# Attention kernel: a head's normalization in three parts behind different pairs, its logarithm two further on, and bias matmuls behind the logits of both blocks

### Which function is being tuned?

```python
def rms_norm(x, w):
    xf = x.astype(jnp.float32)
    y = xf * lax.rsqrt(jnp.mean(jnp.square(xf), -1, keepdims=True) + SUBLN_EPS) * w.astype(jnp.float32)
    return y.astype(x.dtype)
...
        bias = table[t5_bucket(kpos[None, :] - qpos[:, None])].transpose(2, 0, 1)
        logits = jnp.einsum('bqhmd,bkhmd->bhmqk', qb, kh).astype(jnp.float32) * (HEAD_DIM ** -0.5)
        p = jax.nn.softmax(logits + bias[None, :, None], axis=-1)
        w = p[:, :, 0] - lam * p[:, :, 1]
        return jnp.einsum('bhqk,bkhe->bqhe', w.astype(vh.dtype), vh)
...
    o = rms_norm(o, subln_w) * (1.0 - lambda_init)
```

### Which lines change?

- In the plan, a head's `dn` becomes three items: the first right behind the head's last pair, the second one pair later, the third two pairs later. `rs` comes four pairs behind the last one (one before), `db` five pairs behind (two before). An entry for pair p+1 is due as soon as pair p is finished.
- The scaled output half no longer goes through `OBr` but through a buffer of its own, `OBo`, because evictions can now stand between the parts.
- The bias matmuls of a pair of blocks become items of their own (`nb`), behind the logits of both blocks; this holds for differential and window pairs. A block without a bias matmul still signals ScalarE right behind its logits.

```diff
@@ products, at the last pair of a head
                 add('dc', **v)
-                add('dn', **v)
-                later.append((state['pair'] + 2, lambda: add('rs', **v)))
-                later.append((state['pair'] + 3, lambda: head_done(v)))
+                for part in range(3):
+                    later.append((state['pair'] + 1 + part, lambda part=part: add('dn', part=part, **v)))
+                later.append((state['pair'] + 5, lambda: add('rs', **v)))
+                later.append((state['pair'] + 6, lambda: head_done(v)))
...
     def emit(p, n):
         for it in p['items']:
             add('qk', kind=p['kind'], **it)
+        for it in p['items']:
+            add('nb', kind=p['kind'], **it)
         for it in p['items']:
             add('ex', kind=p['kind'], **it)
...
+        OBo = sb("OBo", [128, 512])
...
-                if near is not None:
-                    strip, c0, w = near
-                    for m in range(2):
-                        o = (slot * 2 + m) * 512 + c0
-                        ins = e.matmul(out=psA[:, o:o + w], lhsT=identb[:], rhs=strip, start=False, stop=True,
-                                       skip_group_check=True)
-                ins.then_inc(s_qk, T_.hit('qk', n, s))
+                if near is None:
+                    ins.then_inc(s_qk, T_.hit('qk', n, s))
...
+            def near_bias(n, a):
+
+                s = a['s']
+                slot = s % 2
+                if a['kind'] == 'w':
+                    window_bias(n, a, slot)
+                    return
+                col, near = unit_bias(a)
+                if near is not None:
+                    strip, c0, w = near
+                    for m in range(2):
+                        o = (slot * 2 + m) * 512 + c0
+                        ins = e.matmul(out=psA[:, o:o + w], lhsT=identb[:], rhs=strip, start=False, stop=True,
+                                       skip_group_check=True)
+                    ins.then_inc(s_qk, T_.hit('qk', n, s))
...
-                e.tensor_tensor(out=OBr[:, 0:512], in0=psC[:, 0:512], in1=gate_bc[:, c0:c0 + 512], op=ALU.mult).then_inc(
+                e.tensor_tensor(out=OBo[:], in0=psC[:, 0:512], in1=gate_bc[:, c0:c0 + 512], op=ALU.mult).then_inc(
...
             def normalize(n, a):
                 d = a['d']
+                if a['part'] == 0:
+                    first_map(n, d)
+                elif a['part'] == 1:
+                    second_map(n, d)
+                else:
+                    mine(e.tensor_tensor(out=OBr[:, 0:512], in0=OBf[:], in1=OBf[:], op=ALU.mult), n, ('s', d))
+                    q.wait_ge(s_dv, T_.at('dv', ('s', d)))
+                    e.reduce_sum(out=ssq[:], in_=dap(OBr, 0, [[1040, 128], [128, 4], [1, 128]]), axis=AXX).then_inc(
+                        s_sq, T_.hit('sq', n, d))
```

More of the change, by code:

```diff
@@ L1113, in window_logits, with window_bias @@
                                  start=(x == 0), stop=True, skip_group_check=True)
+            def near_bias(n, a):
[12 more added lines that the diff above has]
+                    ins.then_inc(s_qk, T_.hit('qk', n, s))
+            def window_bias(n, a, slot):
+                c = a['c']
+                keys = window_keys(a['T'], a['qb'])
                 for u in range(2):
@@ L1205, in pe_main @@
                     logits(n, a)
+                elif k == 'nb':
+                    near_bias(n, a)
                 elif k == 'pv':
@@ L1338, in output_half @@
                 q.wait_ge(s_xr[sl], 16 * (y // NFB + 1))
-                mine(e.scalar_tensor_tensor(out=Z[:, c0:c0 + 512], in0=Z[:, c0:c0 + 512], scalar=ALPHA, in1=OBr[:, 0:512],
+                mine(e.scalar_tensor_tensor(out=Z[:, c0:c0 + 512], in0=Z[:, c0:c0 + 512], scalar=ALPHA, in1=OBo[:],
                                             op0=ALU.mult, op1=ALU.add), n, (n, 'z'))
@@ L1377, in normalize, with first_map, second_map @@
                 d = a['d']
+                if a['part'] == 0:
[7 more added lines that the diff above has]
+                        s_sq, T_.hit('sq', n, d))
+            def first_map(n, d):
                 q.wait_ge(s_dc, T_.at('dc', d))
-                mine(e.reciprocal(out=rec[:, 0:8], in_=OBr[:, 128:1040:130]), n, (n, 'rec'))
-                q.wait_ge(s_dv, T_.at('dv', (n, 'rec')))
+                mine(e.reciprocal(out=rec[:, 0:8], in_=OBr[:, 128:1040:130]), n, ('rec', d))
+                q.wait_ge(s_dv, T_.at('dv', ('rec', d)))
                 mine(e.tensor_scalar(out=rec[:, 8:12], in0=rec[:, 4:8], scalar1=neglam[:, 0:1], scalar2=None, op0=ALU.mult),
-                     n, (n, 'neg'))
+                     n, ('neg', d))
                 for qb in range(4):
                     mine(e.tensor_scalar(out=OBf[:, qb * 128:(qb + 1) * 128], in0=OBr[:, qb * 130:qb * 130 + 128],
-                                         scalar1=rec[:, qb:qb + 1], scalar2=None, op0=ALU.mult), n, (n, 'o1', qb))
+                                         scalar1=rec[:, qb:qb + 1], scalar2=None, op0=ALU.mult), n, ('o1', d, qb))
+            def second_map(n, d):
                 for qb in range(4):
-                    q.wait_ge(s_dv, T_.at('dv', (n, 'o1', qb)))
+                    q.wait_ge(s_dv, T_.at('dv', ('o1', d, qb)))
                     o = (4 + qb) * 130
@@ L1391, in normalize @@
                                                  op0=ALU.mult, op1=ALU.add)
[L1392 to L1397, removed]
+                mine(ins, n, ('o', d))
+                q.wait_ge(s_dv, T_.at('dv', ('o', d)))
             for n, a in enumerate(plan):
```

### Where does the old version spend its time?

One profiled execution on the slowest core, in us unless ns is written; L12 is line 12 of the kernel. 1 busy time (PEld: TensorE's weight loads), 2 busy tenths in 40 slices (PEclk: granted clock), 3 DMA queues, 4 the chain that ended last, 5 costly groups with the idle time before them and its releaser, 6 DMA issues.

```text
span 3856.7 us, 73905 instructions; the slowest of 8 cores (3793.2 to 3856.7 us)
## 1 busy us (share of the span) xinstructions
PE 3050.2 (79%) x28440; PEld 1763.5 (46%) x28440; DVE 1102.7 (29%) x2593; ACT 2440.2 (63%) x2525; POOL 150.7 (4%) x224
## 2 busy tenths in 40 slices
PE   0924788688888888788888888888888888888875
PEld 0811344344444444444444444455545555555553
DVE  0201123243532434324333343231032113202213
ACT  0000165566657666576665766677987897799885
POOL 0122000000000000000000000000000000000000
PEclk9966899899999999999999999999999999999999
DMA  9999922933324324243142331221231222122211
GB/s 139 239 90 121 121 73 54 95 87 74 113 53 105 97 64 115 60 100 105 47 124 66 78 107 47 80 75 51 74 96 51 70 74 81 45 63 86 67 59 57
DMA packets 330455, 328.17 MB, mean 85 GB/s; under 512 B 236416, under 2 KB 240896, under 8 KB 328192
## 3 DMA queue, kind: packets, MB, share of 16 engines
q1 hardware_dynamic: 319408, 269.29, 30.1%
q0 software_dynamic: 10704, 54.14, 8.7%
HBM read 246.61 MB, written 76.23 MB: 84 GB/s over the span
## 4 chain that ended last, share of the span: by engine, by line
PE 41%; ACT 20%; issue 14%; DVE 11%; DMA 1%; another core or an unknown queue 1%; ACTq 1%; DVEq 0%; SPq 0%
ACT sb_PT L1224 19%; PE ps_psB L1154 13%; PE ps_psA L1089 7%; PE ps_psC L1180 7%; PE ps_psC L1185 7%; PE ps_psC L1195 3%; PE ps_psA L1097 2%; DVE sb_xg L1267 1%; PE ps_psA L1119 1%; DVE sb_FB L1354 1%; PE ps_psC L1142 1%; DVE sb_OBf L1389 1%; DVE sb_OBr L1334 1%; DVE sb_OBr L1409 1%; PE ps_psA L1111 1%
## 5 line engine op out<-in xcount | busy, mean ns | idle before, releaser
L1224 ACT ACTIVATE sb_PT<-ps_psA,sb_cfar 128x1024 bf16<-128x1024 f32 x1280 | 1343.5, 1111 | 668.6 <-PE ps_psA L1089 502.8
L1154 PE MATMUL ps_psB<-sb_VA,sb_PT 128*128 128x129 bf16 x16384 | 1250.4, 224 | 15.6 <-issue 11.1
L1154 PEld LDWEIGHTS ps_psB<-sb_VA,sb_PT 128*128 128x128 bf16 x16384 | 1030.5, 99 | 407.3 <-issue 264.0
L1089 PE MATMUL ps_psA<-sb_QT,sb_KT 64*128 64x512 bf16 x4096 | 747.5, 390 | 285.2 <-ACT sb_PT L1224 261.7
L1224 ACT ACTIVATE sb_PT<-ps_psA,sb_farS 128x1024 bf16<-128x1024 f32 x768 | 799.9, 1110 | 88.6 <-PE ps_psA L1089 84.2
L1089 PEld LDWEIGHTS ps_psA<-sb_QT,sb_KT 64*128 64x128 bf16 x4096 | 193.6, 93 | 730.9 <-issue 679.9
L1180 PE MATMUL ps_psC<-sb_xg,sb_W 128*128 128x512 bf16 x1352 | 396.8, 395 | 71.1 <-DVE sb_xg L1267 67.9
L1185 PE MATMUL ps_psC<-sb_W,sb_xg 128*128 128x512 bf16 x1280 | 364.4, 393 | 59.7 <-DVE sb_VS L1284 43.4
L1195 PE MATMUL ps_psC<-sb_WO,sb_OT 128*128 128x512 bf16 x768 | 221.9, 381 | 37.5 <-DVE sb_OBr L1334 26.6
L1409 DVE COPY sb_OBr<-ps_psB 128x780 f32<-128x780 f32 x48 | 46.3, 965 | 526.7 <-PE ps_psB L1154 526.7
L749 ACT CAST sb_KS<-ps_psA 128x512 bf16<-128x512 f32 x32 | 18.6, 585 | 273.8 <-DMA kd<-sb_KS 204.8
(11 more groups left out here) (104 smaller groups left out, 1831.0 us busy)
## 6 DMA issues: line engine op xcount, KB each, us to landing
sb_VA<-vd SPq DMA_DIRECT2D x256, 260.0 KB, 3.2
sb_KT<-kd SPq DMA_DIRECT2D x256, 256.0 KB, 2.7
xsb<-xs POOLq DMA_DIRECT2D x16, 1024.0 KB, 18.0
sb_FB<-xp SPq DMA_DIRECT2D x32, 512.0 KB, 5.1
yp<-sb_FB SPq DMA_DIRECT2D x32, 512.0 KB, 2.9
sb_WA<-w_ada SPq DMA_DIRECT2D x8, 1536.0 KB, 16.4
vd<-sb_VS POOLq DMA_DIRECT2D x64, 130.0 KB, 4.2
xpb<-xp POOLq DMA_DIRECT2D x8, 1024.0 KB, 28.1
```

The source lines that it names most:

```text
L1089: ins = e.matmul(out=psA[:, (slot * 2 + m) * 512:(slot * 2 + m + 1) * 512], lhsT=KT[m * 64:(m + 1) * 64, kc:kc + 128], rhs=QT[T % 2][m * 6 ...
L1154: ins = e.matmul(out=psB[:, o:o + 129], lhsT=PT[s % 4][:, c * 128:(c + 1) * 128], rhs=VA[:, vc:vc + 129], start=(i == 0 and c % 3 == 0), s ...
L1224: e.activation(out=PT[s % 4][:], in_=psA[:, slot * 1024:(slot + 1) * 1024], func=AF.Exp, bias=col, scale=1.0).then_inc(s_ex, T_.hit('ex', ...
```

### What were the times without the change?

| what | before |
|---|---|
| time, median of 3 runs | 3847.35 us (3845.02 to 3985.59) |
| the profiled execution's own time | 3858.26 us |
| its span, slowest core (6) | 3856.7 us |
| spans of all cores | 3793.2 to 3856.7 us |
| TensorE busy | 3050.2 us (79%) |
| ScalarE busy | 2440.2 us (63%) |
| VectorE busy | 1102.7 us (29%) |
| ScalarE idle ahead of the logarithm of a head (L1242), waiting for VectorE | 94.5 us, 38 times of 48 |
| ScalarE idle ahead of exponentials, waiting for bias matmuls (L1097) | 163.4 us, 113 times |

### Did it help?

New time over old: 0.9893, so faster.

| what | before | after |
|---|---|---|
| time, median of 4 runs each | 3846.18 us | 3804.78 us (3789.18 to 3816.36) |
| ratio | | 0.9893, 95% interval 0.9848 to 0.9938 |
| spans of the cores in the profiled run | 3793.2 to 3856.7 us | 3746.4 to 3814.3 us |
| time of the profiled run | 3858.26 us | 3816.36 us |
| early stage, median of the 8 cores (range) | 1935.3 us (1917.4 to 1952.2) | 1872.8 us (1864.3 to 1903.4) |

The account below looks back on a forecast made before the run. Taking ScalarE's exponentials as the limit late and TensorE early, the prediction summed -34 - 6 - 27 + 14 = -53 us, from 3847 to 3794 us, 8 times in 10 between 3750 and 3845 us.

Parts of the forecast that it names:

- The logarithm's wait is kept whole in the late stage: At late head ends, ScalarE's and TensorE's waits around the logarithm go: 2.1 us per head, 34 us for 16 heads.
- 6 us for slower matmuls: Late head ends: an estimated 6 us gained, as a logits matmul after the waits took 0.61 us where it took 0.39.
- Half of the early waits for the logarithm come back: Early head ends: of 55 us of waits over 32 heads, half counted as gain, 27 us, because ScalarE has slack there.
- evictions between the parts hardly count: VectorE at head ends: its work stays as long, and evictions between the normalization's parts were given no gain.
- The bias order costs 14 us late: Late near pairs, 3 in each of 16 heads: ScalarE's next exponential starts an estimated 0.3 us later net, 14 us lost.
- Early this hides under TensorE's work: Early stage: the delay from the first block's bias behind the second block's logits costs nothing, as TensorE is the limit.
- The strongest way to slower: Each delayed first bias at 48 near and 32 window pairs late costs 1 us, early gains nothing: 3887 us.

### Why was the prediction right in its total and wrong in several of its terms?

Predicted were 3794 us and a gain of 53 us; measured were 3804.78 us and 41 us. That the total came out is luck: misses of opposite sign, the largest of them 73 us, cancelled. In what follows the early stage is the eight prompt tiles (from the first to the 32nd eviction of `psB`), where TensorE is the limit, and the late stage the sample tiles (from the 32nd to the 48th), where ScalarE's exponentials are; stage times are medians over the 8 cores of one profiled run. In the early stage of the kernel before, TensorE stood still once on five of the cores, for 6.4 to 29.4 us, between the third and the fourth eviction. So the early stage is also given from the fifth eviction on, where no kernel has such a stall. A near pair is one with a key block near the diagonal, which gets its bias by matmuls. The normalization half of the change is the normalization in three parts with the later logarithm and gating; the bias half is the bias matmuls behind the logits of both blocks.

**The main cause of the gain.** Before, the normalization of a head (some 4 us of VectorE) stood right behind the eviction of `psB`, ahead of the eviction of `psC` that the next background matmul on TensorE waits for. Moving it away is worth far more early than the later logarithm. With the normalization half alone the kernel ran at 0.9689 of the time before (3.1% faster), and from the fifth eviction on its early stage took 1590.4 us where it took 1657.7. With only the logarithm and the gating moved, that stretch took 1658.2 us, no less than before. So all of these 67 us come from where the normalization stands (73.0 us over the whole stage, 1917.0 to 1844.0). Left in one piece but put two pairs later, it took 1570.6 us from the fifth eviction on (1829.8 for the whole stage): distance does it, not the cut into parts. On one core this last move made the early stage 93.1 us shorter than with the logarithm and the gating alone, of which 63.2 us were waits for evictions and 28.3 us busy time of TensorE with the same matmuls. At a head end where the eviction came late TensorE idled 4.51 us, and its granted clock was 0.76 and 0.81 in the stretch of 4 us in which that ended and in the next; with the normalization moved it idled 0.29 us and the clock stayed at 1.00. By the Trainium skill ("TensorE: Matmul & The Clock Gate", in the table at its top), VectorE's queue is strictly first in, first out. The trace agrees with that rule: the eviction of a `psC` filled since about 751 us ran at 757.55 us, behind more than 6 us of work that TensorE did not need.

**The main cause of what was lost again.** The new bias order costs, and in both stages. Alone it made the kernel 1.2% slower (1.0120 of the time before); on top of the normalization half it lengthened the late stage from 1312.0 to 1345.2 us, exactly to where it had been, and the early one from 1844.0 to 1872.8. The first block's bias matmul stands behind the second block's logits, and those wait for the last exponential of the pair before. So at one head end ScalarE idled 1.12 and 0.91 us ahead of two near pairs, where with the old order it idled 0.30 us once, and TensorE waits for the late exponentials in turn.

The steps of the prediction:

- *The logarithm's wait is kept whole in the late stage, 34 us, with 6 us for slower matmuls.* Nearly right: of these 40 us, the normalization half alone gave 33.2 us and the logarithm and gating alone 27.5 us.
- *Half of the early waits for the logarithm come back, 27 us; "evictions between the parts hardly count".* This is the step that failed most. The waits went, but the logarithm alone gave some 4 us early (1919.9 to 1915.7 us on the cores where TensorE never waited longer than 12 us, and nothing from the fifth eviction on): ScalarE has so much slack there that they cost nearly nothing. The evictions, which were given nothing, gave 73.0 us. The profile before had the rows for it: TensorE waited 43.5 us for `VS` and 32.0 us for `QT` evictions on core 0, with single waits up to 4.7 us, although one such eviction takes 0.69 us.
- *The bias order costs 14 us late (48 near pairs at 0.3 us).* Mis-sized: 25.7 us alone, 33.2 us on top of the normalization half. The windows, which the sum left out, make 10.6 of the 33.2, and the near pairs 22.6, or 0.47 us for each of 48.
- *"Early this hides under TensorE's work."* Wrong: from the fifth eviction on it cost 18.1 us alone and 21.4 us on top of the normalization half (28.8 over the whole stage). At the window pairs TensorE's waits for exponentials rose from 28.6 to 53.6 us on core 0, and undoing the order for the windows alone brought back 17.4 of the 21.4 us. The busy time of the 256 bias matmuls of the windows on core 0 early did fall, from 64.3 to 53.5 us, but that is less than the waits.
- *The strongest way to slower* charged a full 1 us at each delayed near and window pair, 80 us late. The waits it names are there, about 1 us at a near pair, but some of the wait was there before: the net price is 0.47 us a near pair and 0.33 us a window pair, 33.2 us in all.

With the measured terms (the early ones on such cores: 1919.9 us before, 1844.0 with the normalization half, 1870.8 with both) the sum is -33.2 - 75.9 + 33.2 + 26.8 = -49.1 us over the two stages. The slowest core gained 41 us. Which core is the slowest depends on the stalls (after the change the one with 34.0 us) and on the setup ahead of the first eviction, whose median was 490.9 us before and 499.1 after. Of the change only the bias order of the first head falls into it, and with the bias order alone it was 475.4 us, so this is scatter between runs. How much of the difference each makes in the timed runs was not measured.

The bias order's cost is more on top of the normalization half than alone, 33.2 against 25.7 us late and 21.4 against 18.1 from the fifth eviction on. One reading is that the shorter head ends leave less slack for it; no run here tests that.

### What carries over to other kernels?

When TensorE waits for an eviction that takes far less than the wait, look at what stands ahead of it in the evicting engine's order; work that nobody needs soon belongs where the buffer is being filled, and moving it there in one piece was enough. When a profiled run has a stall on some cores, compare a stretch that has none: here the stalls made a change that gave some 4 us look like one that gave 18. An instruction that releases another engine should not be put behind one that itself waits: here the order in which TensorE was busy for less time was the slower one. When a change has two halves, time each alone; here one gave 3.1% and the other took 1.2%.

### What did the runs show that was not expected?

- Short idle times of TensorE came with longer matmuls: where 63.2 us of waits went on one core, 28.3 us of busy time for the same matmuls went with them, nearly half as much again, and at one head end the granted clock fell from 1.00 to 0.76 and 0.81 around an idle time of 4.51 us. By the Trainium skill ("TensorE: Matmul & The Clock Gate", "What's actually happening"), the clock has just two states, 1.2 and 2.4 GHz. By that rule the 0.76 and 0.81 here are means over both states within 4 us; no row here shows a single instant.
- The bias matmuls of the windows (up to 384 columns) were busy for 53.5 us instead of 64.3, 256 of them, when those of both blocks stand together and not each behind its block's logits. One takes 333 ns in both kernels, so they overlap more. The profile models the ends of matmuls; how much of this is time won is not shown.
- TensorE stalled once between the third and the fourth eviction on some cores of all kernels but one, for up to 34.0 us. Each of the 19 stalls of 5 us or more ended 1.3 to 1.9 us after a packet of instructions was through, and on the core with 34.0 us the queue of these packets had moved nothing for 60 us while the DMA engines were full. So a burst of transfers can probably hold up TensorE where it waits for no data of theirs, and decide which core is the slowest; that was not tested.
